# SiLU as one ScalarE function, with the layer norm's affine step as its scale and bias, in an eight-core decoder layer

## What was changed

The affine step of the layer norm leaves VectorE. ScalarE applies SiLU in eight pieces, one for each block of 128 channels, with the gain as scale and the bias as bias, both per partition. The product of sigmoid and argument leaves VectorE, and the rounding and the remainder read `u_sq` in place of `u_acc`. They also stand one tile's split earlier in the order of each engine. In the feed-forward stage ScalarE applies SiLU in place of the sigmoid, one of the two VectorE passes of a chunk goes, and ScalarE's wait is moved to the pass that is left. Semaphores that are no longer used are gone.

```diff
@@ ScalarE, mixer's tail
             splits.before(T_OA + 2)
-            act.wait_ge(zl_ready, KD)
-            act.activation(u_sq[:, :, :], u_acc[:, :, :], ACT.Sigmoid).then_inc(zs_ready, 1)
-            splits.before(T_OA + 4)
-            act.wait_ge(z_ready, 1)
-            rounded(act, z_t[:, :, HI, :], u_acc[:, :, :], z_hi)
+            act.wait_ge(ln_ready, 1)
+            for k in range(KD):
+                act.activation(u_sq[:, k, :], u_acc[:, k, :], ACT.Silu, scale=par[:, C_LNG + k:C_LNG + k + 1],
+                               bias=par[:, C_LNB + k:C_LNB + k + 1]).then_inc(z_ready, 1)
+            splits.before(T_OA + 3)
+            act.wait_ge(z_ready, KD)
+            rounded(act, z_t[:, :, HI, :], u_sq[:, :, :], z_hi)
             splits.before(T_OC + 3)
@@ ScalarE, feed-forward
-            load_table(ACT.Sigmoid)
+            load_table(ACT.Silu)
...
                 if j:
-                    act.wait_ge(ff_gate, j)
+                    act.wait_ge(ff_prod, j)
                 if j == 0:
                     act.wait_ge(n_rstd, B_X2 + 1)
-                act.activation(sil[:, 0:cols], psum[j % 2][:, 0:cols], ACT.Sigmoid, scale=stat[:, 2, B_X2:B_X2 + 1])\
+                act.activation(sil[:, 0:cols], psum[j % 2][:, 0:cols], ACT.Silu, scale=stat[:, 2, B_X2:B_X2 + 1])\
                    .then_inc(ff_sig, 1)
@@ VectorE, mixer's tail
             v.tensor_tensor(u_acc[:, :, :], u_acc[:, :, :], all_tiles(rstd), ALU.mult).then_inc(ln_ready, 1)
-            v.wait_ge(ln_ready, 1)
-            for k in range(KD):
-                if k % 4 == 0:
-                    splits.before(T_OB + 4 + k // 4)
-                v.tensor_scalar(u_acc[:, k, :], u_acc[:, k, :], par[:, C_LNG + k:C_LNG + k + 1],
-                                par[:, C_LNB + k:C_LNB + k + 1], ALU.mult, ALU.add).then_inc(zl_ready, 1)
             splits.before(T_OA)
             v.wait_ge(gemm_done, T_OB + KD)
             v.wait_ge(g_sig, 1)
             v.tensor_tensor(merged[:, :], psum[1][:, :], gate[0][:, :], ALU.mult).then_inc(m_done, 1)
-            splits.before(T_OA + 3)
-            v.wait_ge(zs_ready, 1)
-            v.tensor_tensor(u_acc[:, :, :], u_acc[:, :, :], u_sq[:, :, :], ALU.mult).then_inc(z_ready, 1)
-            splits.before(T_OA + 5)
+            splits.before(T_OA + 4)
             v.wait_ge(z_hi, 1)
-            remainder(v, z_t[:, :, LO, :], u_acc[:, :, :], z_t[:, :, HI, :], z_lo)
+            remainder(v, z_t[:, :, LO, :], u_sq[:, :, :], z_t[:, :, HI, :], z_lo)
@@ VectorE, feed-forward
                 v.wait_ge(ff_sig, j + 1)
-                v.scalar_tensor_tensor(gated[:, 0:cols], psum[j % 2][:, 0:cols], x2_rstd, sil[:, 0:cols], ALU.mult, ALU.mult)\
-                 .then_inc(ff_gate, 1)
-                v.wait_ge(ff_gate, j + 1)
                 if j >= 2:
                     v.wait_ge(ff_trans, j - 1)
-                v.scalar_tensor_tensor(prod[:, j % 2, 0:cols], psum[j % 2][:, cols:2 * cols], x2_rstd, gated[:, 0:cols],
+                v.scalar_tensor_tensor(prod[:, j % 2, 0:cols], psum[j % 2][:, cols:2 * cols], x2_rstd, sil[:, 0:cols],
                                        ALU.mult, ALU.mult).then_inc(ff_prod, 1)
```

More of the change, by code:

```diff
@@ L283, in build @@
             "mean_ps", "mean_done", "xc_ready", "sq_ready", "var_ps", "root_done", "rstd_done", "ln_ready")
-        zs_ready, zl_ready, z_ready, z_hi, z_lo = sems("zs_ready", "zl_ready", "z_ready", "z_hi", "z_lo")
+        z_ready, z_hi, z_lo = sems("z_ready", "z_hi", "z_lo")
         g_added, g_sig, m_part, m_done, m_trans, m_hi, m_lo = sems(
@@ L297, in build @@
         out_ready = [sem(f"out_ready{i}") for i in range(2)]
-        ff_sig, ff_gate, ff_prod, ff_trans, ff_hi, ff_lo, stored = sems(
-            "ff_sig", "ff_gate", "ff_prod", "ff_trans", "ff_hi", "ff_lo", "stored")
+        ff_sig, ff_prod, ff_trans, ff_hi, ff_lo, stored = sems(
+            "ff_sig", "ff_prod", "ff_trans", "ff_hi", "ff_lo", "stored")
         def split_ready(n):
```

## The program it belongs to

```python
u = c_val * jax.nn.sigmoid(c_gate)
u = causal_depthwise_conv(u, conv_c) + conv_c_bias
u = jax.nn.silu(layer_norm(u, ln_c_gain, ln_c_bias))    # (xc * rstd) * gain + bias, then SiLU
y_c = jnp.einsum("btc,cd->btd", u, w_out_c)
...
merged = ga * y_a + gb * y_b + gc * y_c
x = x + jnp.einsum("btd,de->bte", merged, w_o)
...
def swiglu_ffn(h, w_gate_up, w_down):
    g, u = jnp.split(jnp.einsum("btd,df->btf", h, w_gate_up), 2, axis=-1)
    return jnp.einsum("btf,fd->btd", jax.nn.silu(g) * u, w_down)
```

## Where the time went without the edit

| what | value |
|---|---|
| time, median of 3 runs | 624.75 us (623.54 to 641.31) |
| profiled execution: time / span | 623.59 us / 621.8 us (slowest core; the others 616.0 to 620.9) |
| TensorE, VectorE, ScalarE busy | 590.4 us (95%), 503.1 us (81%), 344.9 us (55%) |
| chain that ended last | TensorE 73%, DMA 13%, VectorE 10%, ScalarE 3% |
| affine step (L1410, VectorE, 128x128) | x8, 2.2 us in all, done by 424.5 us |
| sigmoid of the Conformer branch (L1054, ScalarE, 128x1024) | x1, 1035 ns, from 431.04 us |
| root of the variance (L1043, ScalarE, 128x128) | 416.60 us; the next instruction starts at 416.86 us |
| table loads (L908, ScalarE) | x10, 1283 ns each |
| DMA in 420 to 460 us | 99% busy, 317 GB/s |

### One profiled run, no edit

One profiled execution on the slowest core, in us unless ns is written; L12 is line 12 of the kernel. 1 busy time (PEld: TensorE's weight loads), 2 busy tenths in 40 slices (PEclk: granted clock), 3 DMA queues, 4 the chain that ended last, 5 costly groups with the idle time before them and its releaser, 6 DMA issues.

```text
span 621.8 us, 8764 instructions; the slowest of 8 cores (616.0 to 621.8 us)
## 1 busy us (share of the span) xinstructions
PE 590.4 (95%) x3378; PEld 504.9 (81%) x3378; DVE 503.1 (81%) x793; ACT 344.9 (55%) x433; POOL 33.9 (5%) x61
## 2 busy tenths in 40 slices
PE   4899999999999999999999999998778999999996
PEld 2899989889989889889888887876557977888884
DVE  3763996986995985958949999989979768999995
ACT  5654743425443425235425248767676667877784
POOL 2320200100000100100101000000000000000000
PEclk9899999999999999999999999999889999999999
DMA  8911542613722613404215139999999989999950
GB/s 252 298 43 62 180 136 69 202 37 102 238 69 68 198 42 101 138 34 170 70 58 183 66 134 313 312 286 311 304 334 303 328 283 294 323 336 334 320 189 34
DMA packets 33420, 117.42 MB, mean 189 GB/s; under 512 B 4625, under 2 KB 4785, under 8 KB 33362
## 3 DMA queue, kind: packets, MB, share of 16 engines
q1 hardware_dynamic: 31104, 112.74, 56.1%
q0 software_dynamic: 2128, 3.96, 2.6%
q10 hardware_dynamic: 146, 0.16, 0.1%
HBM read 116.16 MB, written 0.66 MB: 188 GB/s over the span
## 4 chain that ended last, share of the span: by engine, by line
PE 73%; DMA 13%; DVE 10%; ACT 3%; issue 1%; SPq 0%; DVEq 0%
PE ps L356 28%; PE ps L389 17%; PE ps L373 10%; DMA raw_early<-wt 9%; PE ps L370 6%; PE ps L448 5%; DMA w_raw<-wt 4%; PE ps L667 3%; DVE w_lo L334 3%; PE ps L652 2%; DVE u_acc L1245 1%; DVE u_odd L1245 1%; ACT w_hi L329 1%; PE ps L572 1%; PE ps L654 1%
## 5 line engine op out<-in xcount | busy, mean ns | idle before, releaser
L329 ACT ACTIVATE w_hi<-w_raw 128x1024 fp32r<-128x1024 f32 x115 | 120.7, 1057 | 43.6 <-PE ps L373 23.1
L334 DVE TENSOR_TENSOR w_lo<-w_raw,w_hi 128x1024 fp32r<-128x1024 f32 x112 | 135.0, 1218 | 9.3 <-ACT w_hi L329 8.8
L356 PE MATMUL ps<-h_a,w_hi 128*128 128x512 f32 (+1 forms) x304 | 89.6, 380 | 2.4 <-DVE h_a L458 2.4
L373 PE MATMUL ps<-h_b,w_hi 128*128 128x256 f32 (+2 forms) x384 | 91.7, 317 | 0.0
L356 PE MATMUL ps<-h_b,w_hi 128*128 128x512 f32 (+1 forms) x304 | 86.9, 371 | 0.0
L356 PEld LDWEIGHTS ps<-h_a,w_hi 128*128 128x128 f32 x304 | 54.9, 193 | 12.6 <-DVE h_a L458 2.9
L370 PE MATMUL ps<-h_b,w_lo 128*128 128x128 f32 (+2 forms) x384 | 65.1, 251 | 0.0
L356 PEld LDWEIGHTS ps<-h_b,w_hi 128*128 128x128 f32 x304 | 54.8, 188 | 11.0
L370 PEld LDWEIGHTS ps<-h_b,w_lo 128*128 128x128 f32 x384 | 60.9, 188 | 0.0
L373 PEld LDWEIGHTS ps<-h_b,w_hi 128*128 128x128 f32 x384 | 58.8, 192 | 0.0
L389 PE MATMUL ps<-w_hi,n_t 128*128 128x512 f32 x176 | 57.7, 399 | 0.0
(11 more groups left out here) (223 smaller groups left out, 1120.2 us busy)
## 6 DMA issues: line engine op xcount, KB each, us to landing
w_raw<-wt SPq DMA_DIRECT2D x115, 512.0 KB, 4.7
raw_mid<-wt SPq DMA_DIRECT2D x35, 512.0 KB, 15.7
raw_more<-wt SPq DMA_DIRECT2D x28, 512.0 KB, 15.7
raw_early<-wt SPq DMA_DIRECT2D x12, 512.0 KB, 21.8
xin<-x SPq DMA_DIRECT2D x8, 512.0 KB, 12.4
raw_late<-wt SPq DMA_DIRECT2D x7, 512.0 KB, 9.4
raw_last<-wt SPq DMA_DIRECT2D x6, 512.0 KB, 9.9
row<-rows POOLq DMA_DIRECT2D x5, 512.0 KB, 10.1
```

The costliest lines, as they stand in the source:

```text
L329: act.activation(weights(n)[HI], raw(n), ACT.Copy).then_inc(w_hi_done, 1)
L334: eng.tensor_tensor(lo, raw(n), hi.bitcast(F32), ALU.subtract).then_inc(w_lo_p if by_pool(n) else w_lo_v, 1)
L356: last = pe.matmul(o, w[a][:, kd * P:(kd + 1) * P], moving(i, kd, b), start=(kd == 0 and a == b), stop=(kd == KD - 1 and a == LO))
L373: last = pe.matmul(both, w[HI][:, block], moving(kd), start=(kd == 0), stop=(kd == KD - 1))
```

## Forecast, written ahead of the run

It took weight transfers to bound the mixer's tail and TensorE the feed-forward stage, so savings were mostly off the path: 623.6 us minus 0 to 2, likeliest 0.6, gave 623.0 us, range 619.5 to 627.0.

## Timing with the edit

Slower: a run takes 0.78% more time than it did.

The changed kernel takes 628.75 us, median of six runs (627.70 to 643.84), where the kernel before takes 624.14 us. The ratio is 1.0078, with a 95% interval of 1.0055 to 1.0101: it is slower by about 4.9 us (0.0078 x 624.14). Some executions, as the one of 643.84 us here, fall into a slower state of the chip with a lower granted clock; the medians count them, the ratios and intervals leave them out. The profiled execution took 628.59 us, its span is 626.6 us on the slowest core, here core 6.

The account below looks back on a forecast made before the run.

Parts of the forecast that it names:

- transfers set the pace of the mixer's tail: Mixer's tail, 420 to 460 us: weight transfers bound it; TensorE's 4.89 us SiLU wait is followed by 2.88 us idle.
- the size of the pieces: Mixer, ScalarE: eight 128x128 pieces about 0.26 us apart, some 2.1 us, replace a 1.03 us sigmoid; perhaps a 1.28 us table load.
- the earlier start: Mixer's out-projection: TensorE starts it 0 to 2 us earlier, little of which counts because later idle time lengthens.
- the feed-forward saving: Feed-forward stage: VectorE loses six passes of about 0.74 us, some 4.2 us, off the path; TensorE is busy all 92.67 us.
- The reloads that the prediction feared: Feed-forward stage: two 1.28 us reloads in each of six chunks, up to 15.4 us, 639 us; slower by over 2%: 0.03.
- The sum: Whole kernel: 623.6 us minus 0 to 2 us, likeliest 0.6, giving 623.0 us.

## Review

### Why the prediction was wrong

**The main cause.** The kernel became slower, by 4.9 us, because the program holds SiLU's table, not because of what SiLU replaces. The kernel before, with nothing added but one SiLU table load in the feed-forward stage, at about 562 us, and the reload of the sigmoid's table behind it, took 628.41 us, 1.0065 times the time of before (1.0039 to 1.0091). The whole change with the sigmoid wherever it has SiLU took 1.0004 times the time of before (0.9986 to 1.0023).

The time is lost in the transfers of the weights: from about 400 us on, weight tiles 88 to 114 land in 53.4 to 54.7 us (mean of the cores) in the six kernels with SiLU's table, in 51.0 to 52.0 us in the four without it. In the changed kernel tile 114 lands 2.6 us later than before (454.8 against 452.2 us), and the mean span of the cores grows by as much (619.6 to 622.2 us). On the slowest core the first split that waits for this tile starts 4.0 us later (457.25 against 453.23 us), of 4.8 us by which its span is longer.

With the added table load alone, and with SiLU in the feed-forward stage alone (626.38 us, 1.0042 times the time of before), the program is that of before throughout this stretch, and SiLU's table is first loaded long after it. Within the stretch the loss is beside row loads, in which GpSimd copies one 4 KB row to all partitions: beside the four at about 405, 418, 444 and 470 us a 4 KB weight packet takes 250 to 275 ns with SiLU's table, against 221 to 230 ns without it, and 191 to 195 ns outside these loads in either. It is not every row load: beside the ones at about 394 and 480 us packets are no slower with the table (201 to 225 ns) than without it (215 to 232 ns).

**What stays open.** Why a further table in the program slows these packets is not shown. It acts before the table is used, and beside some row loads and not others, each of which copies another row; so it may lie in where the program and its data are placed. That is argued only, as no trace here shows addresses. The Trainium skill ("ScalarE: Activation LUTs", What ACT_TABLE_LOAD costs) says that the runtime builds every set's tables and copies them to the engine's backing slots at model start; no run here shows whether that is the link. Whether any further table would do the same as SiLU's was not tried. The whole change measures 1.0078, and with SiLU in the feed-forward stage alone the kernel measures 1.0042; the difference of some 2 us could be the mixer's longer work on ScalarE, but the kernel with the added table load, whose mixer is that of before, measures 1.0065, so it is not settled.

**Right: transfers set the pace of the mixer's tail.** The prediction said that weight transfers bound this stage and that the wait for the layer-normed SiLU ahead of the Conformer projection is covered by a later wait. The runs bear it out: that wait was 2.47 us with one sigmoid in place of the pieces, 4.62 before, 6.08 with the change (means of the cores), and in all three the first matmul of the next projection came 3.04 to 3.06 us after tile 114 had landed, whose split stands ahead of the rounding of that projection's input.

**Wrong: the size of the pieces, and the earlier start.** The prediction said about 2.1 us for the eight SiLU pieces, by 128x128 rows 0.26 us apart, perhaps one table load, and a start of the Conformer projection 0 to 2 us earlier. The pieces took 3.19 us, the table load of 1.28 us came as well, and TensorE waited 1.5 us longer for the SiLU (6.08 - 4.62) and started that projection 2.1 us later than before (442.0 against 439.9 us), all means of the cores. The view of the instructions on that line in the changed kernel (durations in ns are min/median/max):

```profile
L1055 ACT ACTIVATE u_sq<-u_acc,par x8: 478/480/494, 435.8 to 438.5; 128x128 f32<-128x128 f32 x8
L1055 ACT ACT_TABLE_LOAD  x1: 1283/1283/1283, 434.5 to 434.5; - x1
```

One piece with scale and bias per partition takes 480 ns; 435.8 to 438.5 us is eight starts, 0.39 us apart. The Trainium skill ("ScalarE: Activation LUTs", What ACT_TABLE_LOAD costs) has 186 ns plus 0.833 ns an element, 93 ns for each operand per partition, and an overlap of 93 ns between neighbours: an estimate of 479 ns and 386 ns apart. The trace agrees, with 480 ns. The longer pieces did not lengthen TensorE's wait by themselves: with the eight pieces as sigmoids, which need no table load there, it was 4.55 us, and 3.82 us with no SiLU in the program at all, against 4.62 before. And this step cost little in the end, as the kernel with the pieces but without SiLU took 1.0004 times the time of before.

**Right: the feed-forward saving is off the path.** The prediction said that six VectorE passes of 0.74 us would go without effect, as TensorE is busy throughout. VectorE's busy time in the stage fell by 2.70 us only, of some 4.2 forecast, the stage took 92.68 us where it took 92.67, and the kernel before with that pass taken out and the sigmoid kept took 0.9992 times the time of before. The reloads that the prediction feared, of a table between SiLU and the copies, did not come: the whole program has one table load more than before, the one at the eight pieces.

**Wrong: the sum.** This is the step that failed. The sum, 623.6 minus 0 to 2 us, took the pace of the weight transfers as given: a change of it stood at nothing, without a reason. In the changed kernel that term measured 2.7 us in the landing of tiles 88 to 114 (54.7 - 52.0, means of the cores), and 1.4 to 3.7 us over all pairs of a kernel with SiLU's table and one without (53.4 - 52.0 to 54.7 - 51.0). The range ended at 627.0 us, and the time was 628.75 us.

### What to carry to other kernels

Where a stage is bound by transfers, work taken off the engines saves nothing, and the pace of the transfers can change with a program that looks the same in that stage: a kernel with the suspected ingredient alone, placed where nothing waits for it, and one with everything but it, tell this apart from the edit's own work. When two halves of a change, with different edits in different stages, each cost something, look for what they share. Before many small ScalarE instructions replace one large one, take the cost of a row with the same operands: here a 128x128 piece with scale and bias per partition took 480 ns, where a 128x128 root with a bias alone took 368 ns.

### What was not expected of the hardware

A ScalarE function's table in the program made weight transfers slower over 100 us before that table was loaded (at 562 us, in the kernel that only added it): 312 to 318 GB/s with it, in six kernels, and 324 to 332 GB/s without it, in four, from 400 to 455 us, with the DMA engines 98 to 101% busy in the traces shown. The slower packets are those that run beside four of the loads of one row to all partitions (250 to 275 ns against 221 to 230 ns); beside the load just ahead of these and the one just behind, packets are no slower with the table than without it.
